# A block of attention, retention and routed experts: its first projection and its first two modulation sections in halves

**Profile.** How to read it: one execution, slowest core, us unless ns; L and a number is a source line. 1 busy time by engine, 2 the same in 40 slices (tenths; PEclk the granted TensorE clock), 3 DMA queues, 4 the chain that set the end, 5 groups by cost and what they waited for, 6 DMA issues and landing times.

```text
span 1522.3 us, 24184 instructions
## 1 busy us (share of the span) xinstructions
PE 1130.9 (74%) x10106; PEld 725.8 (48%) x10106; DVE 735.5 (48%) x1119; ACT 260.3 (17%) x419; POOL 15.5 (1%) x35
## 2 busy tenths in 40 slices
PE   5569999999999998676656665665665666567565
PEld 2149999999997884232222222222322222223231
DVE  1048888888978845633332332332233233234225
ACT  2034444444443440000000000000000000000002
POOL 2001000000000000000000000000000000000000
PEclk9869999999999999787888888888788788888878
DMA  9999999999999967999999999999999999999994
GB/s 376 422 362 317 368 335 321 327 348 333 332 362 395 341 241 292 429 428 428 428 429 428 429 428 428 428 430 429 428 427 428 429 430 428 427 428 430 426 427 177
DMA packets 115453, 589.78 MB, mean 387 GB/s; under 512 B 8500, under 2 KB 66868, under 8 KB 78024
## 3 DMA queue, kind: packets, MB, share of 16 engines
q1 hardware_dynamic: 113800, 585.50, 95.3%
q10 hardware_dynamic: 1600, 3.51, 0.6%
HBM read 586.58 MB, written 2.41 MB: 387 GB/s over the span
## 4 chain that ended last, share of the span: by engine, by line
DMA 49%; PE 44%; DVE 4%; issue 1%; SPq 1%; ACT 1%; DVEq 0%; ACTq 0%
DMA ring<-in_w 42%; PE bank L892 12%; PE bank L693 11%; PE bank L703 9%; DMA ring<-in_w_ada 5%; PE bank L715 4%; DMA ring<-in_w_out 1%; PE bank L985 1%; SPq L503 1%; PE bank L631 1%; PE bank L961 1%; PE bank L622 1%; DVE xs L1661 1%; PE bank L907 0%; PE bank L932 0%
## 5 line engine op out<-in xcount | busy, mean ns | idle before, releaser
L892 PE MATMUL bank<-ring,c_route 128*32 128x256 f32 x4032 | 317.7, 485 | 226.8 <-DMA ring<-in_w 215.7
L1661 DVE TENSOR_TENSOR xs<-xs,bank 128x512 f32<-128x512 f32 x248 | 153.8, 683 | 424.1 <-PE bank L985 424.1
L892 PEld LDWEIGHTS bank<-ring,c_route 128*32 128x32 f32 x4032 | 165.1, 138 | 402.1 <-issue 361.9
L1278 DVE TENSOR_TENSOR w_lo<-ring,w_hi 128x1024 fp32r<-128x1024 f32 x144 | 175.8, 1224 | 67.8 <-ACT w_hi L1053 67.6
L1053 ACT CAST w_hi<-ring 128x1024 fp32r<-128x1024 f32 x144 | 151.0, 1051 | 235.3 <-PE bank L693 100.0
L1205 ACT ACTIVATE buf_a<-bank 64x256 f32<-64x256 f32 x32 | 12.1, 378 | 841.6 <-PE bank L892 841.6
L1317 DVE SCALAR_TENSOR_TENSOR ring<-ring,c_act 128x1024 f32<-128x1024 f32 x120 | 153.6, 1280 | 0.0
L693 PE MATMUL bank<-h_hi,w_hi 128*128 128x256 f32 x512 | 147.1, 287 | 5.2 <-DVE w_lo L1278 5.2
L693 PE MATMUL bank<-h_lo,w_hi 128*128 128x256 f32 x512 | 145.8, 285 | 0.0
L693 PE MATMUL bank<-h_hi,w_lo 128*128 128x256 f32 x512 | 145.7, 285 | 0.0
L985 PE MATMUL bank<-buf_a 32*128 32x512 f32 x496 | 73.8, 666 | 83.3 <-DVE xs L1661 77.1
(11 more groups left out here) (271 smaller groups left out, 1012.8 us busy)
## 6 DMA issues: line engine op xcount, KB each, us to landing
ring<-in_w SPq DMA_DIRECT2D x188, 2048.0 KB, 22.9
ring<-in_w_ada SPq DMA_DIRECT2D x48, 2048.0 KB, 9.3
ring<-in_w_in SPq DMA_DIRECT2D x112, 512.0 KB, 7.1
ring<-in_w_out SPq DMA_DIRECT2D x8, 2048.0 KB, 11.1
buf_g<-in_w SPq DMA_DIRECT2D x2, 2048.0 KB, 17.7
ring<-in_w SPq DMA_DIRECT2D x8, 512.0 KB, 19.2
buf_a<-in_x SPq DMA_DIRECT2D x1, 2048.0 KB, 17.0
xs<-in_x SPq DMA_DIRECT2D x1, 2048.0 KB, 13.0
```

The lines of the kernel that those rows point to most:

```text
L892: last = mm(h_ps[g:g + CAP, 0:DE // 2], xe[:, 8 * hf + k, :], w[m][:, k, f * (DE // 2):(f + 1) * (DE // 2)], start=hf == 0 and k == 0, sto ...
L1278: v.tensor_tensor(w_lo[:, qr, :], quarter(place_of_w(u), qr), w_hi[:, qr, :], ALU.subtract).then_inc(w_lo_ready, 1)
L1661: last = v.tensor_tensor(piece, piece, add_ps[(2 * j + half) % 4][:, :], ALU.add)
```

**Old kernel.**

| | before |
|---|---|
| time, median of 3 runs | 1523.84 us (1522.63 to 1526.39) |
| the profiled execution's own time | 1524.09 us |
| its span in the trace | 1522.3 us |
| TensorE (PE) busy | 1130.9 us, 74% |
| VectorE (DVE) busy | 735.5 us, 48% |
| ScalarE (ACT) busy | 260.3 us, 17% |
| HBM read | 586.58 MB, 387 GB/s over the span |
| chain that ended last | DMA 49%, PE 44%, DVE 4% |

**Reference program.**

```python
# x [1, 256, 2048], all arrays float32
c_act = silu(c)                                  # [1, 2048]
mod = c_act @ w_ada + b_ada                      # w_ada [2048, 6 * 2048]
shift_m, scale_m, gate_m, shift_f, scale_f, gate_f = split(mod, 6)
h = rmsnorm(x, norm_mix_w) * (1 + scale_m) + shift_m
qa, ka, va, qr, kr, vr, gr = split(h @ w_in)     # w_in [2048, 7 * 1024]
attn = attention(qa, ka, va)                     # 8 heads of 128; 256 positions are one block: causal, with a slope
ret = retention(qr, kr, vr)                      # 4 heads of 256, in two chunks of 128
ret_out = rmsnorm(ret) * ret_norm_w * silu(gr)
x = x + gate_m * (concat(attn, ret_out) @ w_out) # w_out [2048, 2048]
h2 = rmsnorm(x, norm_ffn_w) * (1 + scale_f) + shift_f
# each token picks one of 4 groups, and in it 2 of 8 experts (32 in all), by softmax of h2 @ routers
y = sum over the 2 picks of weight * ((silu(h2 @ w1[e]) * (h2 @ w3[e])) @ w2[e])  # w1, w3 [2048, 512], w2 [512, 2048]
out = rmsnorm(x + gate_f * y, norm_final_w)
```

**Modification.** The two first sections are loaded by column halves: a chunk holds 1024 columns of shift_m and the same of scale_m, so that after eight chunks the first 1024 columns of h can be made. The first six groups of w_in are multiplied in two passes: quarters 0 to 11 take the first two fourths of the rows for six groups, quarters 12 to 23 the other two, with the sums of the six groups kept open in six banks. Their first four chunks go to places outside the ring and are loaded in pieces 512 columns wide; two of them are issued between the eighth and the ninth start chunk, a third after the tenth. The start chunks of the second half are multiplied between the quarters. The order of transfers behind them, the lag of the w_ada sums (6 to 14 quarters) and the places of attention (a pair each 8 quarters instead of 12) follow from that. The matmuls that spread gate_f go behind the last logits. The first gather, and the first expert's input from it, come ahead of the matmuls and the VectorE work for the experts' first slots, and 10 warming matmuls go.

```diff
-ADA_LAG = 6
+ADA_LAG = 14
+EARLY = 6
...
+def transfer_order():
+
+    order = [("start", j) for j in range(N_S)]
+    for u in range(4, N_W):
+        if u - 4 < N_ADA:
+            order.append(("ada", u - 4))
+        order.append(("w", u))
+    return order
...
+def quarter_of(t):
+
+    if t < 4 * EARLY:
+        half, i = divmod(t, 2 * EARLY)
+        return i // 4 + 3 * (i // 2 % 2), 2 * half + i % 2
+    return divmod(t, 4)
+
+
+def last_quarter(g):
+
+    return 2 * EARLY + 4 * (g % 3) + 3 if g < EARLY else 4 * g + 3
+
+
+SCORE_AT = (21, 29, 37, 45)
+START_AT = (2, 3, 6, 7, 8, 9, 10)
+
+
+def pair_step(t, first, last):
+
+    return [(i, t - at) for i, at in enumerate(SCORE_AT) if first <= t - at <= last]
...
+        spare = buf_b[:, D:D + 3 * 512].rearrange("p (m h t) -> p m h t", m=3, h=2)
+        qkv = [(qT, kT, vv), tuple(spare[:, m] for m in range(3))]
+        early_w = [ring[:, 5, :], buf_g[:, 3072:3072 + CH]]
...
+        start_ps = banks[6:8]
-        group_ps = [banks[2:4], banks[0:2]]
-        score_ps = banks[4:6]
+        xT_ps = banks[0:4]
+        norm_ps = banks[4]
+        group_ps = [banks[2:4], banks[0:2], banks[4:6]]
+        score_ps = [banks[6:8]] + 3 * [banks[4:6]]
...
+        def chunk_of(u):
+
+            return early_w[u % 2] if u < 4 else ring[:, place_of_w(u) % MIX, :]
+
+        def quarter(t):
+
+            u, qr = divmod(t, 4)
+            if u < EARLY:
+                half = chunk_of(u)[:, qr % 2 * D:(qr % 2 + 1) * D].rearrange("p (k n) -> p k n", n=512)
+                return half[:, :, CW * (qr // 2):CW * (qr // 2 + 1)]
+            return chunk_of(u)[:, qr * QUARTER:(qr + 1) * QUARTER].rearrange("p (k n) -> p k n", n=CW)
...
+                kind, u = ORDER[n - MIX]
+                if kind == "start":
+                    sp.wait_ge(start_used, u + 1)
+                elif kind == "w":
+                    sp.wait_ge(w_lo_ready, 4 * u + 4)
                 else:
-                    sp.wait_ge(ada_done, 2 * (old - N_S - 2) + 4)
...
+            def start(i):
+                n = PLACE["start", i]
                 slot_free(n)
-                s, j = n // 8, n % 8
-                sp.dma_start(slot_2048(n), start_v[:, j, :, s * D:(s + 1) * D]).then_inc(arrived[n % MIX], 16)
+                half, j = divmod(i, 8)
+                for s in range(2):
+                    sp.dma_start(slot_start(n)[:, s], start_v[:, j, :, s * D + half * 1024:s * D + (half + 1) * 1024]
+                                 ).then_inc(arrived[n % MIX], 16)
...
+            def win(u):
+                if u >= 4:
+                    slot_free(place_of_w(u))
+                elif u >= 2:
+                    sp.wait_ge(w_lo_ready, 4 * (u - 2) + 4)
+                signal = early_in[u % 2] if u < 4 else arrived[place_of_w(u) % MIX]
+                if u < EARLY:
+                    for i in range(2):
+                        g, kb = quarter_of(4 * u + i)
+                        sp.dma_start(chunk_of(u)[:, i * D:(i + 1) * D].rearrange("p (k n) -> p k n", n=512),
+                                     win_v[kb][:, :, 1024 * g:1024 * g + 512]).then_inc(signal, 16)
+                    return
+                for t in range(4 * u, 4 * u + 4):
+                    g, kb = quarter_of(t)
+                    if g < 3 * PAIRS:
+                        col = 1024 * (g % 3) + CW * (g // 3)
+                    else:
+                        r, m = divmod(g - 3 * PAIRS, 4)
+                        col = 3072 + 1024 * m + CW * r
+                    sp.dma_start(quarter(t), win_v[kb][:, :, col:col + CW]
+                                 ).then_inc(signal, 16)
...
-                start(n)
+            for i in range(2, 8):
+                start(i)
             win(0)
-            for u in range(1, G_IN):
+            win(1)
+            start(8)
+            start(9)
+            win(2)
+            for i in range(10, N_S):
+                start(i)
+            win(3)
+            for u in range(4, G_IN):
+                ada(u - 4)
                 win(u)
-                ada(u - 1)
-                if u == 3:
+                if u == 6:
                     sp.dma_start(b_col[:], b_ada[:, 3 * D:5 * D].rearrange("o (s p k) -> p (o s) k", k=K16, p=P)
                                  ).then_inc(late_in, 16)
                     sp.dma_start(ffn_w[:], norm_ffn_w.rearrange("o (p k) -> p (o k)", k=K16)).then_inc(late_in, 16)
...
+                if u - 4 < N_ADA:
+                    ada(u - 4)
                 wout(u)
-                if u <= N_ADA:
-                    ada(u - 1)
...
+            sp.wait_ge(ada_done, 4 * N_ADA - 4)
+            w13(0, first)
+            sp.wait_ge(w_lo_ready, 4 * (N_W - 1))
+            w13(1, first)
             sp.wait_ge(ada_done, 4 * N_ADA)
-            w13(0, first)
-            for j in range(1, 4):
-                sp.wait_ge(w_lo_ready, 4 * (N_W - 3 + j))
-                w13(j, first)
+            w13(2, first)
+            sp.wait_ge(w_lo_ready, QT)
+            w13(3, first)
             sp.wait_ge(split_used, QT)
             w2_half(0, first)
-            sp.wait_ge(gf_ps, 1)
-            w2_half(1, first)
-            sp.wait_ge(split_used, QT)
             for m in range(2):
                 if m == 1:
                     sp.wait_ge(sq_done, NB + 4 * NB)
                 sp.dma_start(extra[m], w13_v[m][:, 1:2, 0:8, :].rearrange("p o k n -> p (o k) n")).then_inc(extra_in[m], 16)
+            sp.wait_ge(gf_ps, 1)
+            w2_half(1, first)
...
-            def start_chunk(n):
+            def start_chunk(i):
+
+                n = PLACE["start", i]
                 await_chunk(pe, n)
-                s, j = n // 8, n % 8
-                w = slot_2048(n)
+                half, j = divmod(i, 8)
                 for kk in range(2):
-                    for q in range(4):
-                        last = mm(ada_ps[s][32 * q:32 * q + 32, :], c_pad[:, 2 * j + kk, :],
-                                  w[:, kk, q * 512:(q + 1) * 512], start=False, stop=(j, kk) == (7, 1))
+                    for s in range(2):
+                        for q in range(2):
+                            g = 32 * (2 * s + q)
+                            last = mm(start_ps[half][g:g + 32, :], c_pad[:, 2 * j + kk, :],
+                                      slot_start(n)[:, s, kk, q * 512:(q + 1) * 512], start=False, stop=(j, kk) == (7, 1))
...
+            def open_early():
+
+                zeros = c_pad[:, 0:1, 1:17].to_broadcast([P, 32, 16])
+                for bank in banks[0:6]:
+                    mm(bank[:, :], ones[:], zeros, start=True, stop=False)
...
-            for n in range(4):
-                start_chunk(n)
+            for i in range(4):
+                start_chunk(i)
...
+            start_chunk(4)
             pe.wait_ge(evac_dve, 4)
             pe.wait_ge(evac_act, 4)
-            for n in range(8, N_S):
-                start_chunk(n)
-                if n == 11:
-                    pe.wait_ge(shift_rows, 1)
-                    to_columns(0)
-                    norm_columns().then_inc(cols_made, 1)
-            pe.wait_ge(scale_rows, 1)
-            to_columns(1).then_inc(cols_made, 1)
+            pe.wait_ge(mix_w_ready, 1)
+            open_early()
+            for i in range(5, 8):
+                start_chunk(i)
+            pe.wait_ge(shift_rows, 1)
+            to_columns(0).then_inc(cols_made, 1)
...
+            def accumulators(g):
+
+                if g < EARLY:
+                    c0 = CW * (g // 3)
+                    return [bank[:, c0:c0 + CW] for bank in group_ps[g % 3]]
+                return [bank[:, 0:CW] for bank in group_ps[g % 2]]
+
+            def first_and_last(g, kb, k, pw, ph):
+
+                first = (kb, k, pw, ph) == (0, 0, 0, 0) and g >= EARLY
+                return first, (kb, k, pw) == (3, 3, 1) and g not in (0, 1, 2)
...
+                for i, step_ in pair_step(t, 0, 7):
+                    q_, k_, v_ = qkv[i == 1]
+                    if step_ == 0:
+                        pe.wait_ge(p_out, (8, 12, 16, 22)[i])
+                        wait(pe, mix_act, i)
+                        if i == 0:
+                            pe.wait_ge(col_ready, 2)
...
-                if g == 0:
+                if t in (0, 1):
                     pe.wait_ge(h_lo_ready, t + 1)
-                if t % 4 == 0 and g >= 2 and g < G_IN + 2:
+                if t in (2 * EARLY, 2 * EARLY + 1):
+                    pe.wait_ge(h_lo_ready, t - 2 * EARLY + 3)
+                if g in (6, 7) and t % 4 == 0:
+                    pe.wait_ge(p_out, 4 * (g - 5))
+                if t % 4 == 0 and g >= 8 and g < G_IN + 2:
                     pe.wait_ge(p_out, 2 * (g - 1))
                 if t == W_C:
                     pe.wait_ge(mix_lo_ready, 1)
...
                 if g < 3 * PAIRS:
-                    (transposed_quarter if g % 3 < 2 else row_quarter)(t)
+                    (transposed_quarter if quarter_of(t)[0] % 3 < 2 else row_quarter)(t)
```

(190 more changed lines are left out.)

243 lines of the change are left out of this document (98 added, 145 removed).

**Outcome.** The kernel now needs 0.69% less time.

The changed kernel takes 1512.93 us (median of 4 runs, 1512.36 to 1513.43) against 1524.26 us before (4 runs). The ratio is 0.9931, with a 95% interval of 0.9917 to 0.9945: faster by 11.3 us, where 27 us were forecast. The profiled span went from 1522.3 to 1510.6 us, 11.7 us less.

A forecast was written before the change was run, and what follows sets the result against it. Up to the experts, transfers bound the kernel until w_ada's first two sections are in, then TensorE; afterwards transfers. From 1524 us, minus 26 (early quarters), minus 4 (gather), plus 3 (w_out and routing) gave 1497 us, range 1489 to 1508.

The forecast's parts named there:

- 27 us were forecast: Whole kernel: 1524 - 26 - 4 + 3 = 1497 us predicted, range 1489 to 1508 us.
- the 60 us forecast: First projection: the early quarters start at about 60 us, after eleven transfers, and fill the wait for transfers.
- 4 us were forecast: Before the experts: the gather starts when its one-hot is made, so the first hidden layer comes 4 us sooner.
- nine quarters, 26 us: First projection: twelve quarters run between the section halves; nine quarters of 2.9 us, 26 us, leave the path.
- quarter 14 run at 119 us: First projection: quarter 14 runs at about 119 us, where the kernel before is in its fifth quarter.
- the twelve quarters, 35 us from about 60 us on: Between the halves of h: twelve quarters, 35 us, done when the last start chunk lands.
- not 105: Start transfers: with three more weight transfers ahead of it, the last start chunk lands near 105 us.
- waiting for slots means transfers cannot bind: Projection: transfers should not take the gain back, as the queue waited at least 232 of 342 us for ring slots.
- 3 us for three more chunks in w_out: w_out stage and routing: more chunks and VectorE work, later w_ada sums, gate_f's matmuls before routing; 3 us lost.
- The rival of 1530 us: Projection: TensorE waits for transfers from 105 us on, losing the quarters and some 10 us; slower was given 0.03.

**Why the direction was right and the size wrong.**

In what follows, a quarter is 24 matmuls of the projection by w_in (12 in w_out, the projection behind attention); the start chunks are the sixteen transfers of w_ada that both halves of h are made from, eight for each half.

**What the change brought.** The kernel became 11.3 us faster (1524.26 to 1512.93 us), 11.7 us in the profiled spans. The main cause is that twelve quarters of the first projection run before the second half of h exists, while its weights are still being loaded: after projection and attention the changed kernel is 12.0 us ahead (at quarter 112 of 144). Then 4.4 us are lost in w_out, 1.2 us come back where gate_f's matmuls moved behind the last quarter, 4.2 us come from the earlier gather, and 1.3 us are lost up to the end: 12.0 - 4.4 + 1.2 + 4.2 - 1.3 = 11.7.

**Right: the bound and the direction.** TensorE filled what had been a wait for transfers: quarter 0 began at 63.2 us instead of 102.5, near the 60 us forecast. In the expert stage, with transfers as the bound at about 425 GB/s before and after, the shift reached the end nearly whole (13.0 us at its first hidden matmul, 11.7 us at the end).

**Right: the gather.** 4 us were forecast; 4.2 us were measured between the last quarter and the first hidden matmul. With the gather, its expert's input and ten more warming matmuls back in the old place that piece took 28.2 us instead of 23.4, and the kernel 1518.93 us.

**Wrong: nine quarters, 26 us.** This is the step that failed. The prediction had quarter 14 run at 119 us, nine quarters or 26 us ahead of the kernel before; it ran at 130.8 us, and the early quarters brought 12.0 us. Of the 15.3 us by which the spans miss the 27 us forecast, 14.0 are in this term. Two things were mis-sized, and they end within 1.2 us of each other:

- *TensorE's work between the halves.* The prediction counted the twelve quarters, 35 us from about 60 us on, and forgot that the start chunks of the second half are TensorE's work too. The stretch took 53.4 us, TensorE busy 53.36 of them: 38.6 us for the quarters, the first at about half clock (the granted clock from 63.2 to 70 us is 0.58), and 14.8 us for eight start chunks of 1.85 us. It ended at 116.6 us.
- *The transfers.* The last start chunk landed at 110.0 us, not 105. The prediction's own price, twenty transfers of 5.1 us from 4.59 us on, gives 106.6; and they ran at 406 GB/s, where the kernel before has 419. Quarter 12 needs one more, its own weights, which landed at 115.4 us: the sixteen start chunks, x and four chunks of w_in, twenty-one and not twenty. With a third of the matmuls of the twelve quarters left out, 11.5 us of work, the start chunk landed at 109.8 us and quarter 12 began only 3.7 us sooner than in the changed kernel, 1.7 us sooner than in the fastest of three other runs with the same instructions up to there; the chain then stood on the transfer of that fourth chunk.

After TensorE's last start chunk come 6.8 us in which the columns of the second half of h are made and split, and a quarter of 4.5 us that waits for the last part. The kernel before pays the same kind of passage once; the changed one pays it twice, the first time while transfers run, the second time in the open.

**Wrong: that waiting for slots means transfers cannot bind.** The prediction took SyncE's 232 us of waits for slots as proof of slack. They are waits between chunks, and they say nothing of one chunk that stands behind others. Two places took back part of the lead:

- *w_out.* In both kernels a w_ada chunk and the second load of x stand ahead of a w_out chunk. Before, the w_ada chunk was issued first; in the changed kernel x is, and as SyncE holds x back for 10.0 us until w_in's last quarter, the w_ada chunk waited with it, and the transfers nearly stood for 4 us (44 GB/s from 441.2 to 445.2 us). The w_out chunk took 19.7 us to land, where it took 17.3 before. TensorE stood for 5 us, waiting for the low part of the mixed rows (mix_lo), which VectorE makes behind the split of that chunk; the kernel before has 2.6 us of the same wait. The granted clock then fell (0.55 from 474 to 479 us). The lead went from 12.0 to 7.6 us. The prediction had 3 us for three more chunks in w_out, the late w_ada sums and gate_f's matmuls; what was lost from quarter 112 on without the gather is 4.4 - 1.2 + 1.3 = 4.5 us, and the sums were not what cost it. With x and its wait behind the two chunks, the w_out chunk landed after 10.8 us, no wait was left, and the kernel took 1504.89 us, 8.0 us less. That is more than the 4.4 us, as it also removes the 2.6 us that the kernel before still pays.
- *The small loads.* Router, biases and decay now stand between two w_in chunks with little slack, and for nearly 6 us the transfers move 15 to 207 GB/s, where some 410 follow: at first because the packets are small, then because SyncE is still issuing the eleven loads and no weights are under way. Spread over six chunks, the weights behind them landed 6.7 us sooner and the lead after projection was 14.0 us. This is at the edge of what executions vary by: with the same instructions up to there, that lead was 12.0 us in the changed kernel, and 9.8 and 11.4 us in two of the runs.

**Not what happened: transfers pacing the whole projection.** The rival of 1530 us had TensorE wait for weights from 105 us on. From 123.4 to 443.5 us it was busy 317.23 of 320.10 us.

**Open.** No run puts the early quarters alone back; their 12.0 us are read from the two traces, at a place where both kernels have done the same work, and executions vary there by some 2 us. No run moved the fourth w_in chunk or the start chunks against each other, so how much the second passage could gain by another order is not shown. The last 1.3 us in the expert stage are not explained.

**What to carry to other kernels.**

When work is moved into a wait for transfers, sum everything that its engine must do there, and count every transfer that the next step needs, its own input included: here both sums came to 115 to 117 us where 105 was forecast. A queue that waits most of the time is no proof of slack for a single chunk; look for what stands in front of it: a large load, many small ones, or a wait that is not its own. One 2 MB load with its wait, placed ahead of a needed chunk, cost more here (8.0 us) than the earlier gather brought.

**What the runs showed that was not expected.**

A short wait can cost more than its length. TensorE's timeline of the changed kernel behind the 5 us wait for mix_lo (start, duration, line, instruction; in brackets the idle time before):

```profile
474.09 0.76 PE L828 MATMUL bank<-w_hi,mix_hi 128*128 128x512 f32 x1 [4.95 <-DVE mix_lo L1494]
...
474.65 0.63 PE L828 MATMUL bank<-w_hi,mix_lo 128*128 128x512 f32 x1
...
475.08 0.63 PE L828 MATMUL bank<-w_lo,mix_hi 128*128 128x512 f32 x1
...
478.98 0.40 PE L828 MATMUL bank<-w_hi,mix_hi 128*128 128x512 f32 x1
...
479.21 0.40 PE L828 MATMUL bank<-w_hi,mix_lo 128*128 128x512 f32 x1
```

Right behind the wait matmuls start every 0.43 us, from 478.5 us on every 0.23 us: the lower of the two levels, 1.2 GHz, and then 2.4 GHz. The granted clock is 0.55 from 474 to 479 us and 1.00 from 479 to 485 us. The quarter took 4.9 instead of 2.8 us, so 5 us of standing cost 7. Behind its own wait of 2.6 us for the same mix_lo, the kernel before kept the full clock. The Trainium skill, in "TensorE: Matmul & The Clock Gate", section "Wait — 56ns, not 53.3ns?", gives 426.7 ns and 215.7 ns from start to start for 512 columns at the two levels; the trace agrees at the lower level, with 430 ns, and has some 6% more at the upper one, 230 ns, which is the figure to use here.
